# Down passes of the previous tile set between the gate and up chunks of the next, in a feed-forward inside one decoder layer

### What is the reference?

```python
def _swiglu(x, w_gate, w_up, w_down):
    return (jax.nn.silu(x @ w_gate) * (x @ w_up)) @ w_down

def _decoder_layer(x, ...):
    x = _layer_norm(DN_ALPHA * x + 0.5 * _swiglu(x, f1g, f1u, f1d), ln_g[0], ln_b[0])
    m, s_new, new_k, new_v = _mixer(x, w_in, w_out, gn_w, sinks, ret_state, k_buf, v_buf)
    x = _layer_norm(DN_ALPHA * x + m, ln_g[1], ln_b[1])
    x = _layer_norm(DN_ALPHA * x + 0.5 * _swiglu(x, f2g, f2u, f2d), ln_g[2], ln_b[2])
    return x, s_new, new_k, new_v
```

### Which lines change?

In the loop, the 18 down passes of the tile before no longer stand after the third gate and up chunk: six of them (three token tiles) follow each of the three chunks. VectorE adds in the same order: after a chunk's multiplication it adds one bank, splits h, and adds five more banks. Before, it added nothing until the third chunk. The tiles outside the loop keep their order, as do loads, rounding and splitting of the weights.

```diff
-        def down(f, s):
-            pe.wait_ge(down_split, f + 1)
-            for t in range(TOKEN_TILES):
+        def down(f, s, part=None):
+
+            if part in (None, 0):
+                pe.wait_ge(down_split, f + 1)
+            for t in range(TOKEN_TILES) if part is None else range(3 * part, 3 * part + 3):
                 if t in (0, 2, 5):
                     pe.wait_ge(h_lo_done, number(f, chunk_of_tile(t)) + 1)
...
         def step(f, s):
             for c in range(NC_):
                 gate_up(f, s, c)
-            down(f - 1, 1 - s)
+                down(f - 1, 1 - s, c)
...
         def step(f, s):
-            h_and_split(f, s, 0)
-            h_and_split(f, s, 1)
-            h_chunk(f, s, 2)
-            add_down(f - 1, 1 - s, range(3))
-            split_h(f, s, 2)
-            add_down(f - 1, 1 - s, range(3, DOWNS))
+            for c in range(NC_):
+                h_chunk(f, s, c)
+                add_part(f - 1, 1 - s, 6 * c)
+                split_h(f, s, c)
+                add_down(f - 1, 1 - s, range(6 * c + 1, 6 * c + 6))
```

### What did one profiled run look like?

The page is one execution under the profiler, slowest core; times in us unless marked ns, Lnnn a source line. Parts: engine busy times, 40 slices in busy tenths (PEclk is TensorE's granted clock), DMA queues, the critical chain, the costliest instruction groups (busy, mean ns, idle before and its releaser), DMA issues. The chain is left out here.

```text
span 2311.6 us, 31137 instructions
## 1 busy us (share of the span) xinstructions
PE 2216.6 (96%) x12117; PEld 1999.6 (87%) x12117; DVE 941.6 (41%) x1579; ACT 452.4 (20%) x799; POOL 513.3 (22%) x253
## 2 busy tenths in 40 slices
PE   5999999999999989999898899899999999999996
PEld 5999999999999879997677458799999999999995
DVE  3344343443434570002133545633443434434347
ACT  3111112111111221111123540211111111111111
POOL 3212212122122131212121422222112121121213
PEclk8999999999999999999797699999999999999998
DMA  7110111101101021110103011010101101011011
GB/s 255 38 54 27 54 43 38 54 27 54 53 29 55 29 77 49 43 36 22 58 19 132 5 75 49 19 55 28 54 27 54 54 27 54 27 54 49 33 55 77
DMA packets 37801, 118.39 MB, mean 51 GB/s; under 512 B 5863, under 2 KB 10599, under 8 KB 37487
## 3 DMA queue, kind: packets, MB, share of 16 engines
q1 hardware_dynamic: 37743, 117.58, 14.2%
HBM read 106.29 MB, written 11.27 MB: 51 GB/s over the span
## 5 line engine op out<-in xcount | busy, mean ns | idle before, releaser
L110 PE MATMUL bank<-x_hi,f_w_hi 128*128 128x362 f32 (+1 forms) x2112 | 694.1, 329 | 32.2 <-DVE f_h_full L481 15.0
L112 PE MATMUL bank<-x_hi,f_w_low 128*128 128x362 f32 (+1 forms) x2112 | 694.0, 329 | 0.0
L352 POOL TENSOR_TENSOR f_w_low<-f_w_raw,f_w_hi 128x1024 fp32r<-128x1024 f32 x132 | 316.6, 2414 | 1197.8 <-ACT f_w_hi L279 1197.8
L501 DVE TENSOR_TENSOR acc<-bank,acc 128x512 f32<-128x512 f32 x756 | 500.2, 689 | 14.1 <-PE bank L414 5.8
L110 PEld LDWEIGHTS bank<-x_hi,f_w_hi 128*128 128x128 f32 x2112 | 399.6, 189 | 35.3 <-issue 16.8
L481 DVE TENSOR_TENSOR f_h_full<-bank,f_silu 128x362 f32<-128x362 f32 (+1 forms) x132 | 70.7, 536 | 831.8 <-PE bank L112 828.0
L112 PEld LDWEIGHTS bank<-x_hi,f_w_low 128*128 128x128 f32 x2112 | 399.7, 189 | 0.0
L111 PE MATMUL bank<-x_low,f_w_hi 128*128 128x362 f32 (+1 forms) x1056 | 347.2, 329 | 0.0
L111 PE MATMUL bank<-x_lo,f_w_hi 128*128 128x362 f32 (+1 forms) x1056 | 346.1, 328 | 0.0
L413 PE MATMUL bank<-f_w_hi,f_h_lo 128*128 128x512 f32 x720 | 281.7, 391 | 0.0
L414 PE MATMUL bank<-f_w_low,f_h_hi 128*128 128x512 f32 x720 | 281.6, 391 | 0.0
(11 more groups left out here) (156 smaller groups left out, 2184.2 us busy)
## 6 DMA issues: line engine op xcount, KB each, us to landing
f_w_raw<-ffn_in SPq DMA_DIRECT2D x132, 512.0 KB, 4.3
rp_w_raw<-w_ret_in SPq DMA_DIRECT2D x16, 512.0 KB, 3.5
acc<-x_rows_in SPq DMA_DIRECT2D x1, 4096.0 KB, 13.7
kept_rows<-acc SPq DMA_DIRECT2D x8, 512.0 KB, 2.7
ow_raw<-w_out_in SPq DMA_DIRECT2D x8, 512.0 KB, 11.2
y_out<-acc SPq DMA_DIRECT2D x8, 512.0 KB, 2.6
n_rows<-ln_rows_in SPq DMA_DIRECT2D x6, 512.0 KB, 7.7
gp_stage<-w_att_in SPq DMA_DIRECT2D x6, 512.0 KB, 3.5
```

Of the source, the lines that this page charges most:

```text
L110: pe.matmul(out, wh, xh, start=first, stop=False)
L112: return pe.matmul(out, wl, xh, start=False, stop=last)
L352: pool.tensor_tensor(flat(w_lo[s][j]), flat(w_raw[s][j]), flat(w_hi[s][j]).bitcast(F32), ALU.subtract).then_inc(done, 1)
L501: dve.tensor_tensor(acc[r, t, d], down_ps[(n + 2 * s) % 4][r, :], acc[r, t, d], ALU.add).then_inc(down_free, 1)
```

### What were the times without the change?

| | |
|---|---|
| median of three runs | 2312.28 us (2310.28 to 2313.9) |
| profiled execution, its own time and its span | 2313.4 us, 2311.6 us |
| PE (TensorE matmul) busy | 2216.6 us, 96% of the span |
| PEld (TensorE weight load) busy | 1999.6 us, 87% |
| DVE (VectorE) busy | 941.6 us, 41% |
| ACT (ScalarE), POOL (GpSimd) busy | 452.4 us and 513.3 us, 20% and 22% |

### What was expected?

It took TensorE, busy without a wait, to bound the kernel where the change acts: nothing to gain, no wait opened, and slow down-block starts that can cost 3 us over 38 steps. It gave 2314 us, range 2308 to 2321, without showing a sum.

### Faster or slower?

Change in run time: +0.26%.

The kernel with the change took 2319.4 us (median of 13 runs, 2315.74 to 2323.62) against 2312.77 us (13 runs, 2309.3 to 2316.76): a ratio of 1.0026 with a 95% interval of 1.0018 to 1.0035, or 4 to 8 us slower. The time lies in the stated range, but not within the 0.2% of no change that had the largest chance.

The account below looks back on a forecast made before the run.

Parts of the forecast that it names:

- the stated range: Whole kernel: a time from 2308 to 2321 us, around a forecast of 2314 us.
- the 0.2% of no change that had the largest chance: Whole kernel: time within 0.2% of before, chance 0.77, against 0.06 for faster and 0.17 for slower.
- takes no work away: In the loop: the change removes no matmul, load or addition and only moves passes within a step of 35.96 us.
- TensorE bounds the loops: In a first feed-forward stretch, TensorE is busy for all 200 us at clock 1.00, VectorE for 77 us.
- wait for no bank and no weight: In each third, the second addition ends about 0.5 us before the sixth pass needs it; weights are ready well before.
- the rival that it feared most: Sixth pass of each third waits 0.1 us for its bank: 11 us over 114 thirds, 2324 us; slower had chance 0.17.
- a term of the right kind: Start of each down block: ten matmuls at 0.231 us against 0.227; three blocks add 0.08 us per step, 3 us over 38.
- VectorE and ScalarE using PSUM: Start of a down block: perhaps the reason its first ten matmuls are slower, some 0.04 us.

### Why was the prediction right, and where it was not?

**The main cause.** The kernel is 6 us slower (ratio 1.0026, interval 1.0018 to 1.0035). 3.5 us of the 6 are shown: in the two loops TensorE does the same matmuls at a slower pace, without a wait, because the change makes six switches per step between gate and up matmuls and down matmuls instead of two. A step of the loop grew from 35.96 to 36.04 us in the first feed-forward and from 36.29 to 36.39 in the second. Over 19 steps each, that is 1.5 and 2.0 us. Of this, 1.9 us are down matmuls, which stay at some 0.232 us for a while behind gate and up matmuls before they settle at 0.227: per step they grew from 12.28 to 12.36 us in the first loop and from 12.45 to 12.47 in the second. The other 1.5 us are gate and up matmuls, nearly all in the second loop, where they grew from 23.85 to 23.92 us a step; in the first they kept their 23.68. (Each block is counted here from its second load on, because the first distance still has the pace of the block ahead.)

Neither VectorE nor ScalarE makes it. With VectorE's additions cut to 32 of 512 columns (the rest of the sums left out) and its other work moved behind each block, VectorE was busy for 0.57 of the 2.90 us of a slow start (2.44 in the changed kernel), and ScalarE, GpSimd and the DMA not at all. The steps stayed at 36.04 and 36.39 us and the slow loads at the same distances. So the slow start is TensorE's own; what in it sets the pace no run showed.

**What held.** The prediction was 2314 us, with no change beyond 0.2% as the likeliest case; the time came out inside its range and 5 us above it. It said that the change takes no work away, that TensorE bounds the loops, and that it would wait for no bank and no weight. The view of waits lists no wait of TensorE in either loop after the change, so the rival that it feared most, a bank freed late in each third of the passes (2324 us), did not come. It also named a term of the right kind: the first ten matmuls of a down block go at 0.231 us against 0.227 later, and three blocks have three such starts, 0.08 us a step. In the first feed-forward just 0.08 us a step was measured. The three starts were not equal, though: the six passes behind the first, second and third chunk lost some 0.06, 0.01 and 0.04 us, where one block had lost 0.04.

**The step that failed: the size of that term and its reason.** The prediction laid the slow start, with a perhaps, to VectorE and ScalarE using PSUM; the run with both nearly idle showed the same slow start, twelve loads in 2.78 us. And it took the term as 3 us in 38 equal steps, of which its 2314 counts about half (2312.28 and 3 would be 2315). The two loops lost 3.5 and the whole kernel 6. That 3 comes so near to 3.5 is in part luck: the down matmuls cost 1.4 us in the first loop and 0.5 in the second, not 1.5 in each, and the 1.4 us of the gate and up matmuls were put at nothing. The time grows with the number of blocks, as four kernels show that differ in it and in where the blocks stand, with VectorE's additions in the same order as the passes:

| down blocks per step | step, first loop (us) | step, second loop (us) | time (us) | ratio to before |
|---|---|---|---|---|
| 1 (before) | 35.96 | 36.29 | 2312.96 | |
| 2 | 36.01 | 36.31 | 2315.72 | 1.0009 (0.9995 to 1.0022) |
| 3 (the change) | 36.04 | 36.39 | 2319.32 | 1.0023 (1.001 to 1.0035) |
| 6 | 36.11 | 36.46 | 2321.87 | 1.0035 (1.0021 to 1.005) |

Steps are means over the 19 of a loop; the six blocks stand behind each gate half and each up half of a chunk. The step grows with every further block, while the time with two blocks is not told apart from that before. With the three blocks in the first feed-forward alone the kernel took 2313.99 us (1.001, 1.0 to 1.0019), and only the first loop's step grew.

**What the second feed-forward adds.** There it was mostly the pace of a gate and up chunk that changed. In every other step of the kernel before, the second chunk went at 0.163 us a load; 45 loads of it, in the timeline of weight loads:

```profile
1706.17 0.19 PEld L110 LDWEIGHTS bank<-x_hi,f_w_hi 128*128 128x128 f32 x1
...
1713.52 0.19 PEld L110 LDWEIGHTS bank<-x_hi,f_w_hi 128*128 128x128 f32 x1
```

In the changed kernel that chunk, which now follows down passes, goes at 0.167; again 45 loads:

```profile
1636.10 0.19 PEld L111 LDWEIGHTS bank<-x_lo,f_w_hi 128*128 128x128 f32 x1
...
1643.60 0.19 PEld L111 LDWEIGHTS bank<-x_lo,f_w_hi 128*128 128x128 f32 x1
```

7.50 us against 7.35, so 0.16 us for the 48 loads of the chunk, or 0.08 us a step of the 0.10 by which this loop's step grew. With the down passes in two blocks, behind the second and third chunk, none stand between the first and second chunk, and there this chunk kept its pace; 45 loads:

```profile
1631.19 0.19 PEld L112 LDWEIGHTS bank<-x_hi,f_w_low 128*128 128x128 f32 x1
...
1638.54 0.19 PEld L112 LDWEIGHTS bank<-x_hi,f_w_low 128*128 128x128 f32 x1
```

That is 7.35 us again, so this chunk lost its quick pace only with down passes set ahead of it. That is no rule for all chunks: the first chunk of a step follows down passes in both kernels, and in every other step of this loop its 48 loads took 7.85 us, 0.163 us each. The prediction's rows show a step of the first feed-forward alone, where the pace of these chunks stayed as it was, and it took it for fixed.

The slow pace of down matmuls, too, is not always a start alone there. In the kernel before, every other down block of the second feed-forward kept it to its end. Its first load and the gate load behind it, for such a block and for the next one:

```profile
1612.51 0.19 PEld L412 LDWEIGHTS bank<-f_w_hi,f_h_hi 128*128 128x128 f32 x1
...
1625.05 0.19 PEld L110 LDWEIGHTS bank<-x_hi,f_w_hi 128*128 128x128 f32 x1
...
1648.95 0.19 PEld L412 LDWEIGHTS bank<-f_w_hi,f_h_hi 128*128 128x128 f32 x1
...
1661.17 0.19 PEld L110 LDWEIGHTS bank<-x_hi,f_w_hi 128*128 128x128 f32 x1
```

The same 54 matmuls took 12.54 us and then 12.22, so three short blocks added little here.

**What stays open.** Of the 6 us the two loops explain 3.5. The rest may go with the granted clock and is not settled. Among all runs of both kernels, at a mean granted clock of 0.964 seven of the changed kernel took 2319.7 us on average and four of before 2315.4; at 0.966 six took 2316.5 and eleven 2312.4. So at the same clock the difference is 4.0 to 4.3 us, not far from the loops' 3.5. The changed kernel's runs have a mean clock of 0.9648 against 0.9657, and by the same runs 0.002 of clock is worth some 3 us, so 0.0009 is worth about 1.4. In two traces each, the 8 us around the last gate and up chunk ran at a granted clock of 0.58 and 0.57 after the change, and 1.00 and 0.79 before, where 0.5 is the lower of the two levels, 1.2 GHz. TensorE waits 3.3 us for VectorE just there in both kernels, and the clock fell there in one trace of the kernel before, so the fall is not new. Nor does the new order of passes always bring the long one: with the same order and VectorE's work cut, the granted clock from 2280 to 2292 us was 0.86, against 0.72 in both traces of the changed kernel and 1.00 and 0.86 before. Whether the change makes the fall longer, or two traces happened to show it, was not found out.

**How the profile misled.** By the share of busy time TensorE was full before the change, 200 of 200 us in a stretch of the first feed-forward. It was as full after the change, with the steps longer. The Trainium skill, page "Perfetto Trace Analysis", section "Identifying the Most-Contended Engine", says that matmul busy time is not a good measure of how close a kernel is to its bound; this trace agrees, with TensorE's matmuls busy in all of both loops at two different paces. The distance between weight loads is what tells them apart.

### What carries over to other kernels?

On an engine that never waits, a new order has no wait to take away, but it can change the engine's pace: each further block of down passes cost 0.02 to 0.05 us a step in the first feed-forward here, with nothing waiting and no engine busier. Keep passes of one shape together unless the order takes a wait away, and measure a loop by the distance between equal instructions of successive steps, which repeats to 0.01 us here where whole runs of one kernel scatter by 8 us and more. To ask whether a neighbour engine slows another, make the neighbour nearly idle and compare the distances.

### What did the hardware show that I had not expected?

- The pace of one and the same gate and up chunk is not fixed. At full granted clock, chunks of 362 or 364 columns went at 0.160, 0.163 or 0.167 us a load, the same in every second step to a hundredth, and a chunk could move from one pace to another (0.163 to 0.167) when other matmuls ran ahead of it. What sets it no run showed.
- Down matmuls of 512 columns mostly settle at 0.227 us; in every other step of the second feed-forward before the change they stayed at 0.233 through all 54. The Trainium skill, page "TensorE: Matmul & The Clock Gate", section "Back-to-back issue gap", gives about 131 ns for a sustained stream of weight loads and matmuls of 512 columns. The trace does not agree for these fp32 parts, and its 0.227 us decides.
- How long a down block starts slowly depends on more than the chunk ahead. In the first feed-forward it took ten loads at 0.232 us behind the second chunk when that chunk came right after the first one. When down passes stood between the two chunks, the six passes behind the second were the quickest, 4.04 us against 4.08 behind the first.
